# Second block of token features ahead of the second key panel; key panels used on two blocks in turn; chain squares and one turn moved by a product

## The chip, the cores and the metric

The kernel runs on the 8 NeuronCores of one Trainium2 chip in one launch. The time is that of the slowest core, in microseconds (us) of the device. TensorE (PE), VectorE (DVE), ScalarE (ACT) and GpSimd (POOL) of a core each work through their own list of instructions in order and wait for one another with semaphores; SyncE (SP) issues nearly all DMA transfers.

## The reference

One decoder layer over 512 tokens of 1024 features, in float32. What matters here:

```python
xn = rmsnorm(x, g_mix)
proj = xn @ w_in
(b_a, c_a, h_a, q, k, v, qi, ki, wi, qm, gate_logits) = jnp.split(proj, ...)
q = rmsnorm(q.reshape(B, T, N_HEADS, HEAD_DIM), q_norm_g)
k = rmsnorm(k.reshape(B, T, N_HEADS, HEAD_DIM), k_norm_g)
y_b = dsa_attention(q, k, v, qi, ki, wi) @ w_b_out
merged = gates[:, :, 0] * y_a + gates[:, :, 1] * y_b + gates[:, :, 2] * y_m
x = x + merged @ w_o
up = causal_dwconv(rmsnorm(x, g_ffn) @ w_up, conv_f_w)
gate, val = jnp.split(up, 2, axis=-1)
return x + (jax.nn.silu(gate) * val) @ w_down
```

`dsa_attention` scores every key with an indexer of 8 heads (`qi`, `ki`, `wi`), keeps the best 128 of each query and attends to these alone. `y_m` attends to 256 memory tokens.

## The kernel before, in words

Each core computes 64 of the 512 tokens to the end (with 4 tokens ahead of them, 68 rows), but keys, values and the indexer's keys of all 512 tokens, on every core again. All weights are streamed as 76 panels of at most 1 MB, in the order of their use, through a few buffers `raw`. Most matmuls are done in three terms: ScalarE writes the rounded high part of a panel (`whi`, L848), VectorE the remainder (`wlo`, L1045), and TensorE adds high x high, high x low and low x high (`product`, L1177 to L1179). The token features get the same treatment: `xn_hi` on ScalarE (L817), `xn_lo` on VectorE (L996). The first key panel is split in quarters (L838, L1036).

One list `steps`, made by `plan()`, sets the order on all engines: every engine walks through it and does its own part of each step. `product` adds a product of TensorE; `later(n, step)` puts a step behind the n-th product from now. SyncE's transfers stand in an order of their own, written out by hand (from L595), and land in about that order.

The opening: panels `("k", 0)` and `("k", 1)` hold 256 key columns each. A key product ("product", ("k", half, pair), part) is 24 matmuls of 256 columns for one block of 128 tokens, block 2 * pair + part, on panel `half`. Two of them fill a bank and complete a chain: ScalarE squares the bank (L706), scaled by the tokens' norm factors; VectorE sums by head (L907, L909); GpSimd takes the power of -1/2 and multiplies (L671, L676); VectorE applies it (`qn`, L1058, the step "chain norm"); TensorE transposes the result (L1196, "turn") and ScalarE copies it into `kT` (L763). The norm factors of the tokens come from a square on ScalarE (L805) and a power on GpSimd (L650). Here the blocks were taken in turn, each on both panels.

Then come the products of the indexer: queries (`qi`, panels 2 and 3), keys (`ki`, 24 matmuls of 512 columns), and the queries `q` (panels 4 and 5). `key factors` (L1407) spreads the norm factors over the keys, VectorE scales the key product with them (L915), ScalarE and VectorE write `k_stack` (L726, L917), and TensorE turns the indexer's queries (two turns, `qi_tok`) for `q_stack`. The first indexer score (L1421) needs both. The turns share two banks: a turn waits until the turn before the last has been read. After the products `v` and the top-k rounds come attention, the gates and the merge.

The merge: for each half of 512 columns, products `wa`, `wy` and `wm` are weighted with the gates and added by VectorE (L930, L934) into `merged`; a turn ("mg", half) transposes it, ScalarE copies the high part `mT_hi` (L791) and VectorE the low part `mT_lo` (L957), and the output products `wo` use both. VectorE adds them to x (L938), TensorE transposes x for the last part, the feed-forward layer, whose products follow one another to the end.

## Time and profile before

| | us |
|---|---|
| median of 3 runs (lowest, highest) | 312.33 (311.9, 315.57) |
| the profiled execution | 313.36 |
| its span, first to last instruction of the slowest core (7) | 311.6 |
| spans of all eight cores | 307.7 to 311.6 |
| TensorE busy on core 7 | 284.1 |
| VectorE busy on core 7 | 236.3 |

The profile records one execution, with start and length of each instruction and what each engine waited for. All times in it count from the first instruction of the core in question. The execution's own time holds some 1.8 us besides the span. The rows of the order of time give start, length, engine, line and operation with its shapes, and in brackets how long the engine had been idle and which instruction or transfer released it; "issue" means that the profile shows no releaser.

### The profile page before, as it was taken

The numbers are of one execution on the slowest core, as the hardware profiler recorded it, in microseconds if no ns is written. First come the engines' busy times: TensorE is split into PE (matmuls) and PEld (weight loads), VectorE is DVE, ScalarE is ACT, GpSimd is POOL, SyncE is SP. The second block draws the span as 40 slices with busy tenths as digits, with TensorE's granted clock in tenths as the row PEclk, the third lists the DMA queues.
The fourth block names the chain that finished last, engine by engine and source line by source line (L and its number), as shares of the span: only waits on it lengthen the run. The fifth ranks groups of instructions, "written<-read, shape, count | busy, mean of one in ns | idle before, by whom it ended". The sixth has DMA issues, their size and how long they took to land.

```text
span 311.6 us, 5181 instructions; the slowest of 8 cores (307.7 to 311.6 us)
## 1 busy us (share of the span) xinstructions
PE 284.1 (91%) x1970; PEld 215.5 (69%) x1970; DVE 236.3 (76%) x441; ACT 169.4 (54%) x287; POOL 25.9 (8%) x37
## 2 busy tenths in 40 slices
PE   0669999999999999999769999979999999999994
PEld 0569995799946996355436755646999887777731
DVE  1465798697689999999979788998576778766333
ACT  3467994885187136777289787653354335331001
POOL 2002752051001020000000000000000000000000
PEclk9999999999999999999997999999999999999999
DMA  6999979984038961999967999999999999999911
GB/s 157 243 296 326 309 281 303 312 302 143 0 135 300 290 223 45 344 326 308 348 247 259 304 321 327 341 349 337 341 337 339 336 328 349 331 336 343 341 61 34
DMA packets 13272, 85.29 MB, mean 274 GB/s; under 512 B 1532, under 2 KB 1660, under 8 KB 3904
## 3 DMA queue, kind: packets, MB, share of 16 engines
q1 hardware_dynamic: 12760, 83.83, 81.7%
q0 software_dynamic: 272, 1.05, 1.1%
q8 instruction: 16, 0.26, 0.3%
q10 hardware_dynamic: 216, 0.09, 0.1%
q14 instruction: 8, 0.07, 0.1%
HBM read 84.70 MB, written 0.26 MB: 273 GB/s over the span
## 4 chain that ended last, share of the span: by engine, by line
issue 38%; PE 36%; DVE 17%; DMA 4%; ACT 3%; SPq 1%; POOL 0%; POOLq 0%; ACTq 0%; DVEq 0%
PE bank L1177 6%; DVE wlo L1045 6%; PE bank L1179 6%; PE bank L1178 6%; PE bank L1499 6%; PE bank L1224 4%; DMA raw<-panel 4%; DVE work L1087 2%; ACT whi L848 2%; DVE m L1086 1%; PE bank L1250 1%; PE bank L1246 1%; PE bank L1251 1%; DVE taps L1148 1%; PE bank L1196 1%
## 5 line engine op out<-in xcount | busy, mean ns | idle before, releaser
L1045 DVE TENSOR_TENSOR wlo<-raw,whi 128x1024 fp32r<-128x1024 f32 (+1 forms) x96 | 110.9, 1200 | 18.1 <-ACT whi L848 17.6
L848 ACT ACTIVATE whi<-raw 128x1024 fp32r<-128x1024 f32 (+1 forms) x96 | 94.3, 1035 | 8.2 <-DMA raw<-panel 4.1
L1224 PE MATMUL bank<-x_t,raw 128*128 128x66 f32 x352 | 54.9, 251 | 0.2 <-DVE xo_lo L976 0.2
L1224 PEld LDWEIGHTS bank<-x_t,raw 128*128 128x128 f32 x352 | 51.9, 190 | 0.7 <-issue 0.7
L1177 PE MATMUL bank<-whi,xn_hi 128*128 128x256 f32 x128 | 38.5, 301 | 13.5 <-DVE wlo L1036 10.8
L1178 PE MATMUL bank<-whi,xn_lo 128*128 128x256 f32 x128 | 38.0, 297 | 0.0
L1179 PE MATMUL bank<-wlo,xn_hi 128*128 128x256 f32 x128 | 38.0, 297 | 0.0
L1177 PEld LDWEIGHTS bank<-whi,xn_hi 128*128 128x128 f32 x128 | 26.3, 205 | 14.4 <-issue 10.2
L1177 PE MATMUL bank<-whi,xo_hi 128*68 128x512 f32 (+2 forms) x96 | 35.6, 375 | 0.0
L1179 PE MATMUL bank<-wlo,xo_hi 128*68 128x512 f32 (+2 forms) x96 | 34.7, 364 | 0.0
L1178 PE MATMUL bank<-whi,xo_lo 128*68 128x512 f32 (+2 forms) x96 | 34.6, 364 | 0.0
L1178 PEld LDWEIGHTS bank<-whi,xn_lo 128*128 128x128 f32 x128 | 26.4, 206 | 0.2
L1179 PEld LDWEIGHTS bank<-wlo,xn_hi 128*128 128x128 f32 x128 | 26.2, 205 | 0.0
L833 ACT ACTIVATE silu<-conv 128x128 f32<-128x128 f32 x11 | 3.4, 310 | 36.2 <-DVE conv L1157 36.2
L1250 PE MATMUL bank<-whi,xo_lo 128*66 128x256 f32 x72 | 22.5, 312 | 0.0
L1246 PE MATMUL bank<-whi,xo_hi 128*66 128x256 f32 x72 | 22.5, 312 | 0.0
L1251 PE MATMUL bank<-wlo,xo_hi 128*66 128x256 f32 x72 | 20.3, 281 | 0.0
L1499 PE MATMUL bank<-raw,hid 128*64 128x512 f32 x88 | 20.2, 599 | 0.0
L671 POOL TENSOR_TENSOR c_stats<-c_stats,m_half 128x8 f32<-128x8 f32 (+3 forms) x8 | 15.2, 1900 | 57.9 <-DVE c_stats L909 57.9
L1177 PEld LDWEIGHTS bank<-whi,xo_hi 128*68 128x68 f32 (+1 forms) x96 | 13.6, 141 | 8.4 <-issue 2.2
L1177 PE MATMUL bank<-whi,memn_hi 128*128 128x256 f32 x64 | 18.5, 290 | 0.0
L1179 PEld LDWEIGHTS bank<-wlo,xo_hi 128*68 128x68 f32 (+1 forms) x96 | 13.5, 140 | 6.9 <-issue 0.4
(205 smaller groups left out, 506.2 us busy)
## 6 DMA issues: line engine op xcount, KB each, us to landing
raw<-panel SPq DMA_DIRECT2D x71, 1024.0 KB, 10.9
raw<-panel SPq DMA_DIRECT2D x4, 512.0 KB, 10.8
x_tok<-x SPq DMA_DIRECT2D x4, 512.0 KB, 17.6
raw<-panel SPq DMA_DIRECT2D x2, 592.0 KB, 21.7
x_feat<-x_features SPq DMA_DIRECT2D x1, 1024.0 KB, 16.0
mem_feat<-mem_features SPq DMA_DIRECT2D x1, 1024.0 KB, 10.6
mem_tok<-mem POOLq DMA_DIRECT2D x1, 1024.0 KB, 15.9
x_feat<-x_features SPq DMA_DIRECT2D x2, 256.0 KB, 5.6
```

The costliest lines, as they stand in the source:

```text
L671: pool.tensor_tensor(st[:, 16:16 + n], st[:, 8:8 + n], m_half[0:rows, 0:n], ALU.pow).then_inc(c_pow, 1)
L848: act.activation(whi[split_at[p] % N_SPLIT][:, sl], raw[place[p]][:, sl], ACT.Copy)\
L1045: dve.tensor_tensor(wlo[at][:, sl], raw[place[p]][:, sl], whi[at][:, sl], ALU.subtract)\
L1087: link(dve.match_replace(work[:, :], m8[:, :], src[:, :], FILL))
L1177: pe.matmul(o, a[0], b[0], start=start, stop=False)
L1178: pe.matmul(o, a[1], b[0], start=False, stop=False)
L1179: return pe.matmul(o, a[0], b[1], start=False, stop=stop)
L1224: return pe.matmul(ps[:, c * UPR:(c + 1) * UPR], w[:, k, c * P:(c + 1) * P], x2_t[:, k, :], start=start, stop=stop)
L1246: pe.matmul(tb[0:UPR, 0:COLS], x2_hi[:, k, :], w[0][:, k, :], start=k == 0, stop=False)
L1250: pe.matmul(tb[0:UPR, 0:COLS], x2_lo[:, k, :], w[0][:, k, :], start=False, stop=False)
L1251: last = pe.matmul(tb[0:UPR, 0:COLS], x2_hi[:, k, :], w[1][:, k, :], start=False, stop=k == KD - 1)
L1499: last = pe.matmul(s_bank[half][c * OWN:(c + 1) * OWN, :], hid[:, k0 + c, :], w[:, c, at], start=k0 == 0, stop=k0 == FT - 2)
```

## The change

Four edits, all of order: (1) SyncE loads the features of block 1 ahead of key panel 1, and ScalarE and VectorE prepare them ahead of that panel; (2) each key panel is used on two blocks in turn, panel 0 on blocks 0 and 1, panel 1 on blocks 0 and 1, then the same for blocks 2 and 3; (3) the squares and sums of a chain are a step "squares" of their own, put into the list by `chain` behind whatever steps and due turns follow the product that completes the bank; for the first key chain alone it is `later(1)`, so a product later; (4) the turn ("mg", 0) stands one product earlier.

```diff
--- before.py
+++ after.py
@@ -96,32 +96,38 @@
             agenda.remove(entry)
 
     def chain(key):
+        if key == ("k", 0, 0):
+            later(1, ("squares", key))
+        else:
+            add(("squares", key))
         later(2, ("chain norm", key))
         later(7 if key == ("k", 1, TB // 2 - 1) else 5 if key[0] == "k" else 4, ("turn", key))
 
     indexer = [("idx", h) for h in range(IH)]
     rounds = [("topk", r) for r in range(TOPK // 8)]
     add(("consts",), ("features", 0), ("split first", 0), ("split first", 1), ("features", 1))
-    add(*(("split first", q) for q in range(2, 4)), ("split", 1), ("split low", 1), ("features", 2),
+    add(*(("split first", q) for q in range(2, 4)), ("features", 2), ("split", 1), ("split low", 1),
         ("features", 3))
     for p, (kind, i) in enumerate(panels):
         if kind == "k":
 
-            for b in range(TB) if i == 0 else ():
-                for half in range(2):
-                    if (b, half) == (1, 0):
-                        add(("norm", 0), ("norm", 1))
-                    if (b, half) == (2, 0):
-                        add(("norm", 2), ("norm", 3), ("split", 2), ("split low", 2))
-                    if (b, half) == (2, 1):
-                        add(("features", 4), ("norm", TB))
-                    if (b, half) == (TB - 1, 0):
-                        add(("factors",), ("split", 3), ("split low", 3))
-                    if (b, half) == (TB - 1, 1):
-                        add(("split", N_SPLIT), ("split low", N_SPLIT))
-                    product("product", ("k", half, b // 2), b % 2)
-                    if b % 2 == 1:
-                        chain(("k", half, b // 2))
+            if i == 1:
+                continue
+            order = [(half, 2 * pair + b) for pair in range(TB // 2) for half in range(2) for b in range(2)]
+            for n, (half, b) in enumerate(order):
+                if n == 2:
+                    add(("norm", 0), ("norm", 1))
+                if n == 4:
+                    add(("norm", 2), ("norm", 3), ("split", 2), ("split low", 2))
+                if n == 5:
+                    add(("features", 4), ("norm", TB))
+                if n == 6:
+                    add(("factors",), ("split", 3), ("split low", 3))
+                if n == 7:
+                    add(("split", N_SPLIT), ("split low", N_SPLIT))
+                product("product", ("k", half, b // 2), b % 2)
+                if b % 2 == 1:
+                    chain(("k", half, b // 2))
             continue
         if (kind, i) == ("wo", 3):
             add(("turn", ("x2", 0)))
@@ -186,7 +192,7 @@
         elif kind in ("wa", "wm", "wy"):
             product("product", (kind, i), 0)
             if kind == "wm":
-                later(2 - i, ("turn", ("mg", i)))
+                later(1, ("turn", ("mg", i)))
             add(*low_last)
         elif kind == "wo":
             product("product", ("wo", i % 2), i // 2)
@@ -600,8 +606,8 @@
             sp.dma_start(first[:, 0:half, :], source[0][:, 0:half, :]).then_inc(first_landed, 16)
             load_features(1, slice(half * P, KD * P))
             sp.dma_start(first[:, half:KD, :], source[0][:, half:KD, :]).then_inc(raw_landed[0], 16)
+            load_features(2, slice(KD * P, KD * 2 * P))
             load_panel(1)
-            load_features(2, slice(KD * P, KD * 2 * P))
             load_features(3, slice(KD * 2 * P, KD * T))
             for i in range(3):
                 load_tokens(i)
@@ -663,7 +669,7 @@
                             pool.wait_ge(hi_done, hi_upto(p, piece))
                             pool.tensor_tensor(wlo[at][:, sl], raw[place[p]][:, sl], whi[at][:, sl], ALU.subtract)\
                                 .then_inc(lo_done["pool"], 1)
-                elif kind == "product" and step[1] in chain_of and step[2] == 1:
+                elif kind == "squares":
                     c = chain_of[step[1]]
                     _, n, rows = chain_shape(step[1])
                     st = c_stats[0:rows, c % 2, :]
@@ -847,7 +853,9 @@
                         sl = piece_slice(p, piece)
                         act.activation(whi[split_at[p] % N_SPLIT][:, sl], raw[place[p]][:, sl], ACT.Copy)\
                            .then_inc(hi_done, 1)
-                elif kind == "product":
+                elif kind == "squares":
+                    after_product(step[1], 1)
+                elif kind == "product" and step[1] not in chain_of:
                     after_product(step[1], step[2])
                 elif kind == "turn":
                     after_turn(step[1])
@@ -1044,7 +1052,9 @@
                             dve.wait_ge(hi_done, hi_upto(p, piece))
                             dve.tensor_tensor(wlo[at][:, sl], raw[place[p]][:, sl], whi[at][:, sl], ALU.subtract)\
                                .then_inc(lo_done["dve"], 1)
-                elif kind == "product":
+                elif kind == "squares":
+                    after_product(step[1], 1)
+                elif kind == "product" and step[1] not in chain_of:
                     after_product(step[1], step[2])
                 elif kind == "chain norm":
                     key = step[1]
```

What the diff doesn't show is how the single list moves. On VectorE, in the opening, `c_stats<-sq` are the sums of a chain and `qn` its normalisation. Before:

```order
12 L984 TENSOR_SCALAR n_stats<-n_stats 128x1 [waits norm_sum] x2
13 L907 TENSOR_REDUCE c_stats<-sq 128x8 [waits chain_sq]
14 L909 TENSOR_SCALAR c_stats<-c_stats 128x8 [waits dve_step]
15 L907 TENSOR_REDUCE c_stats<-sq 128x8 [waits chain_sq]
16 L909 TENSOR_SCALAR c_stats<-c_stats 128x8 [waits dve_step]
17 L984 TENSOR_SCALAR n_stats<-n_stats 128x1 [waits norm_sum] x2
18 L1045 TENSOR_TENSOR wlo<-raw,whi 128x592 [waits weight_hi_done] x2
19 L1058 TENSOR_TENSOR qn<-bank,c_stats 128x512 [waits chain_rstd]
```

The same place in the changed kernel, whose line numbers are higher by 6 to 10:

```order
12 L992 TENSOR_SCALAR n_stats<-n_stats 128x1 [waits norm_sum] x2
13 L915 TENSOR_REDUCE c_stats<-sq 128x8 [waits chain_sq]
14 L917 TENSOR_SCALAR c_stats<-c_stats 128x8 [waits dve_step]
15 L1068 TENSOR_TENSOR qn<-bank,c_stats 128x512 [waits chain_rstd]
16 L915 TENSOR_REDUCE c_stats<-sq 128x8 [waits chain_sq]
17 L917 TENSOR_SCALAR c_stats<-c_stats 128x8 [waits dve_step]
18 L992 TENSOR_SCALAR n_stats<-n_stats 128x1 [waits norm_sum] x2
19 L1053 TENSOR_TENSOR wlo<-raw,whi 128x592 [waits weight_hi_done] x2
```

The normalisation of the first chain moved from behind the split of panel 2 to between the sums of the first and the second chain.

On TensorE, behind the indexer's key product (`xn_lo,whi` are its last matmuls), `qn` is the turn of the third key chain and `qi_tok` are the two turns of the indexer's queries. Before:

```order
267 L1179 MATMUL bank<-xn_lo,whi 40x512
268 L1177 MATMUL bank<-whi,xo_hi 68x512
...
279 L1179 MATMUL bank<-wlo,xo_hi 68x512
280 L1196 MATMUL bank<-ident,qn 128x128 x4
281 L1196 MATMUL bank<-ident,qi_tok 32x68 x8
282 L1177 MATMUL bank<-whi,xo_hi 68x512
```

In the changed kernel:

```order
267 L1189 MATMUL bank<-xn_lo,whi 40x512
268 L1206 MATMUL bank<-ident,qn 128x128 x4
269 L1187 MATMUL bank<-whi,xo_hi 68x512
...
280 L1189 MATMUL bank<-wlo,xo_hi 68x512
281 L1206 MATMUL bank<-ident,qi_tok 32x68 x8
282 L1187 MATMUL bank<-whi,xo_hi 68x512
```

The third chain's turn moved ahead of the 12 matmuls of the first query product; the query turns kept their place.

On TensorE in the merge, `merged` is the turn ("mg", 0), `ya` belongs to the product ("wa", 1), `yb` to ("wy", 1) and `ym` to ("wm", 1). Before:

```order
949 L1179 MATMUL bank<-wlo,ya_hi 68x512
950 L1177 MATMUL bank<-whi,yb_hi 68x512
...
961 L1179 MATMUL bank<-wlo,yb_hi 68x512
962 L1196 MATMUL bank<-ident,merged 128x68 x4
963 L1177 MATMUL bank<-whi,ym_hi 68x512
```

In the changed kernel:

```order
949 L1189 MATMUL bank<-wlo,ya_hi 68x512
950 L1206 MATMUL bank<-ident,merged 128x68 x4
951 L1187 MATMUL bank<-whi,yb_hi 68x512
...
962 L1189 MATMUL bank<-wlo,yb_hi 68x512
963 L1187 MATMUL bank<-whi,ym_hi 68x512
```

The turn moved ahead of the 12 matmuls of ("wy", 1). With it VectorE's `mT_lo` moved ahead of one weight split and of the merge of ("wy", 1), and ScalarE's `mT_hi` ahead of one weight copy.

## Rows read from the trace of the kernel before

**Rows 1.** Cores: span and mean granted TensorE clock of cores 0, 2 and 7.

```profile
core 0: 311.0 us, clock 0.988
...
core 2: 308.4 us, clock 0.994
...
core 7: 311.6 us, clock 0.993
```

**Rows 2.** The page, part 1: busy us, share of the span, instructions (core 7).

```profile
PE 284.1 (91%) x1970; PEld 215.5 (69%) x1970; DVE 236.3 (76%) x441; ACT 169.4 (54%) x287; POOL 25.9 (8%) x37
```

**Rows 3.** Order of time, TensorE, core 7: start us, us, engine, line, operation [idle before <- releaser].

```profile
19.36 0.58 PE L1177 MATMUL bank<-whi,xn_hi 128*128 128x256 f32 x1 [2.74 <-DVE wlo L1045]
...
24.22 0.28 PE L1178 MATMUL bank<-whi,xn_lo 128*128 128x256 f32 x1
...
30.13 0.28 PE L1177 MATMUL bank<-whi,xn_hi 128*128 128x256 f32 x1
```

**Rows 4.** Order of time, ScalarE, core 7, 16 to 41 us.

```profile
16.99 2.00 ACT L848 ACTIVATE whi<-raw 128x1024 fp32r<-128x1024 f32 x2 [3.56 <-DMA raw<-panel]
19.17 2.45 ACT L817 ACTIVATE xn_hi<-x_feat,cst 128x128 fp32r<-128x128 f32 x8 [0.18 <-DMA x_feat<-x_features]
...
38.07 1.29 ACT L848 ACTIVATE whi<-raw 128x592 fp32r<-128x592 f32 x2
...
40.62 2.01 ACT L848 ACTIVATE whi<-raw 128x1024 fp32r<-128x1024 f32 x2 [0.53 <-DMA raw<-panel]
```

**Rows 5.** Order of time, TensorE, core 7, 54.9 to 59.6 us.

```profile
56.54 0.41 PE L1196 MATMUL bank<-ident,qi_tok 68*32 68x68 f32 x4 [0.54 <-ACT kT L763]
...
59.57 0.40 PE L1421 MATMUL bank<-k_stack,q_stack 96*68 96x512 f32 x1
```

**Rows 6.** Order of time, TensorE, core 2.

```profile
24.20 0.28 PE L1177 MATMUL bank<-whi,xn_hi 128*128 128x256 f32 x1
...
54.95 0.41 PE L1196 MATMUL bank<-ident,qi_tok 68*32 68x68 f32 x4 [1.35 <-ACT kT L763]
```

**Rows 7.** Order of time, TensorE, core 0.

```profile
57.52 0.41 PE L1196 MATMUL bank<-ident,qi_tok 68*32 68x68 f32 x4 [1.33 <-ACT kT L763]
```

**Rows 8.** Order of time, VectorE, core 7, 31 to 53 us.

```profile
31.48 0.69 DVE L907 TENSOR_REDUCE c_stats<-sq 128x8 f32<-128x512 f32 x1 [0.99 <-ACT sq L706]
...
41.71 2.36 DVE L1045 TENSOR_TENSOR wlo<-raw,whi 128x1024 fp32r<-128x1024 f32 x2 [0.29 <-ACT whi L848]
...
52.81 0.68 DVE L915 TENSOR_TENSOR rl<-bank,rl 32x512 f32<-32x512 f32 x1
```

**Rows 9.** Order of time, ScalarE, core 7, the third chain's copy into kT.

```profile
55.80 0.69 ACT L763 ACTIVATE kT<-bank,cst 128x512 f32<-128x512 f32 x1 [0.99 <-PE bank L1196]
```

**Rows 10.** Order of time, GpSimd, core 7, 32 to 70 us.

```profile
32.45 1.64 POOL L671 TENSOR_TENSOR c_stats<-c_stats,m_half 128x8 f32<-128x8 f32 x1
...
34.94 1.61 POOL L650 TENSOR_TENSOR n_stats<-n_stats,m_half 128x1 f32<-128x1 f32 x2
...
64.63 4.36 POOL L671 TENSOR_TENSOR c_stats<-c_stats,m_half 68x8 f32<-68x8 f32 x1 [15.78 <-DVE c_stats L909]
```

**Rows 11.** Order of time, TensorE, core 7, the merged half's transposes.

```profile
198.83 0.40 PE L1177 MATMUL bank<-whi,yb_hi 128*68 128x512 f32 x1
...
206.74 0.41 PE L1177 MATMUL bank<-whi,mT_hi 128*68 128x512 f32 x1 [1.95 <-issue]
```

**Rows 12.** Order of time, VectorE, core 7, 199 to 216 us.

```profile
199.09 0.69 DVE L934 TENSOR_TENSOR merged<-merged,gates 68x512 f32<-68x512 f32 x1
...
206.16 0.43 DVE L957 SCALAR_TENSOR_TENSOR mT_lo<-bank,mT_hi 128x272 fp32r<-128x272 f32 x1
...
210.98 4.64 DVE L1045 TENSOR_TENSOR wlo<-raw,whi 128x1024 fp32r<-128x1024 f32 x4
215.53 0.68 DVE L938 TENSOR_TENSOR x<-x,bank 68x512 f32<-68x512 f32 x1
```

**Rows 13.** Order of time, TensorE, core 7, the first transposes of x.

```profile
216.65 0.41 PE L1196 MATMUL bank<-ident,x 68*128 68x68 f32 x4
```

## The prediction

> **What bounds the kernel now.** I read the cores first: core 7 sets the time with a span of 311.6 us, core 0 follows with 311.0 and core 2 has 308.4 [rows 1]. The page gives the bound: TensorE is busy for 91% of the span [rows 2], so a change must shorten or move one of its few idle stretches. I then followed its order of time on three cores, and behind each idle stretch the engine named as its releaser.
>
> The first stretch is the opening. Behind block 0 on the first key panel TensorE idles 2.74 us and starts again at 19.36, when VectorE has split the second key panel [rows 3]. That panel reached ScalarE at 16.99, and the features of block 1 only at 19.17 [rows 4]. From 19.36 the 23 matmuls up to 24.22 start every 0.211 us (256 columns at the 1.2 GHz level); the 50 from there to 30.13 start every 0.118 us (the 2.4 GHz level) [rows 3]. Block 2 begins at 30.13.
>
> The second stretch decides whether an earlier opening is worth anything. On core 7 the last turn of the indexer queries waits until 56.54 for ScalarE's copy into kT, and the first indexer score starts at 59.57, 3.03 later [rows 5]. Core 2 is a natural experiment: its TensorE was already inside block 2 at 24.20, 5.9 us ahead of core 7, yet its last query turn started at 54.95, after 1.35 us of waiting for the same copy [rows 6]. Only 1.6 us of the 5.9 were left. Core 0, the second slowest, waits 1.33 us there [rows 7]. So behind block 3 another chain limits: panel 4 lands, VectorE splits it, and with three splits, two normalisations and four mask operations in a row VectorE reaches the key product's scaling at 52.81, 11.1 us after the split began at 41.71 [rows 8]. ScalarE then copies k_stack and is free for kT at 54.81; on core 7 it waits 0.99 us more, until 55.80, for TensorE's turn [rows 9]. Behind the first score the cores run alike: 311.6 - 59.6 = 252.0 us on core 7; with 3.03 added to the turns, 308.4 - 58.0 = 250.4 on core 2 and 311.0 - 60.5 = 250.5 on core 0.
>
> **The opening.** Nothing is added or removed: the same 192 key matmuls, transfers and copies are reordered. The block 1 features (512 KB) pass the second panel (1 MB) on SyncE's queue. The pair's last byte stays where it was, so the panel arrives when the features used to, 2.2 us later (19.17 for 16.99), and becomes usable at 19.36 + 2.2 = 21.5. Until then TensorE now has block 1 on the first panel: 24 matmuls, 2.8 us at the faster and 5.1 us at the slower pitch, from 16.6 on, so to between 19.4 and 21.7. Then two products of 2.84 on the second panel: block 2 starts at 27.2 to 27.4 instead of 30.13, up to 2.9 us earlier. ScalarE and VectorE copy the same things in another order and finish block 2 and 3 features as before, so nothing there is late at 27.2.
>
> What is late next: the kT copy. Its chain hangs on the landing of panel 4 and on VectorE's 11.1 us, both unchanged (the same operations stand between, two only trade places). The turn of the third chain moves ahead of the first query product, 12 matmuls or 2.8 us, so it is out of the way on every core; the last query turn then waits for kT alone. On core 7 that takes the 0.99 us away; on cores 0 and 2, which already wait for the copy, nothing. TensorE's gain of 2.9 shows up as a wait of over 2 us before that turn. Term: core 7 -1.0, core 0 zero.
>
> **The squares a product later.** Where VectorE used to reduce both first chains (the second at 31.48 [rows 8]) it now normalises the first chain in between, and that waits for GpSimd's power and multiply, which before ended at about 32.5, when the next power began [rows 10]. The second reduction thus moves to about 33.15, 1.67 later, and with it GpSimd's next power and the two token factors behind it, which ended at 34.94 + 1.61 = 36.55 and will end at 38.2 [rows 10]. The squares of chain three need them, and now stand ahead of ScalarE's copy of panel 3, which began at 38.07 [rows 4]. Behind them queue the copies of panels 3 and 4 and, through them, the 11.1 us chain. Squares and copy of panel 3 change places at no cost, but start 0.1 late; the first copy into kT, 0.69 long as the one in [rows 9], now also stands ahead of the copy of panel 4, which however waited 0.53 us for its panel until 40.62 [rows 4]. That is 0.1 + 0.7 - 0.5 = 0.3 at most, and less where the panel lands late: I take +0.2 on every core, by the 1.64 us power row. The bounds: -0.5, if the 0.53 us before the copy of panel 4 were not its landing and go, and +2.7, if the power takes 4.36 us as in the row at 64.63 instead of 1.64 [rows 10]. The later squares of the query and memory chains I take at nothing: at least one indexer or top-k step stands between each reduction and its normalisation, and TensorE's turns for them come a product later still; the cover is gone if a power there takes longer than such a step.
>
> The row at 64.63 ran beside a stream of VectorE operations with two operands in SBUF. The Trainium skill ("SBUF — State Buffer", section "Who interferes with whom") says that such an operation shuts out a GpSimd operation that reads SBUF until it ends, and that the one issued first wins. By this rule the moved power, issued just ahead of a weight split, would run its 1.6 us and only its successors would wait; if it is issued behind, it costs what the second rival below costs. The trace agrees with the rule as far as the two lengths go, 1.64 and 4.36.
>
> **The merged turn.** The transposes of the first merged half pass one product of 12 matmuls: from behind ("wy", 1) to ahead of it, to 198.83 [rows 11]. Its operand is only there at 199.09 + 0.69 = 199.78, as VectorE is behind [rows 12]. So TensorE waits about 1.1 us there, with two products and the copies for them queued behind: a cost of +1.1. In exchange VectorE's low half of the transposed tile comes right after the third product's merge, near 203.0, and not behind another split and two merges at 206.16 [rows 12]. TensorE's wait for it, which ends at 206.74 after 1.95 us [rows 11], goes entirely: by then two products have ended, at 205.7, so the output product starts 1.0 earlier. Part is given back: the addition into x at 215.53 comes directly behind four weight splits on VectorE [rows 12] and moves by only 0.2 to 0.3, to about 215.25, ending at 215.9; TensorE reaches the transposes of x at 215.65 instead of 216.65 [rows 13] and starts them at about 216.1. Term: -0.5 on every core; bounds -1.0 (nothing given back) and +1.1 (the wait is paid and the old one stays). Behind it TensorE leads again, so the term reaches the end.
>
> **Sum.** Core 7: 311.6 - 1.0 + 0.2 - 0.5 = 310.3. Core 0: 311.0 + 0.2 - 0.5 = 310.7, which becomes the slowest. The profiled execution took 313.36, 1.8 more than its span, so it would become 312.5: 0.9 less. The median of the runs shown is 312.33, 1.0 below that execution; I take the same 0.9 off it: 311.4 us.
>
> **The rivals.**
> - *The opening's gain passes.* All cores keep the 2.9 us: -2.9 - 0.5 against 312.33 gives 308.9 us. For it: TensorE is the busiest engine. Against: core 2 lost 4.3 of its 5.9 us at the kT copy. Chance 0.10.
> - *GpSimd makes the third chain late.* At about 34.1 on core 7 the moved power meets the split of the third panel and takes 4.36 instead of 1.64 us. The squares, and through ScalarE's order the copies of panels 3 and 4, come 2.7 late; this decides as soon as GpSimd's factors end clearly behind 38.07. Core 0 then has 311.0 + 2.7 - 0.5 = 313.2, 1.6 above today's slowest: 313.9 us, slower. For it: rows of both lengths. Against: the long one needed a VectorE list without a gap, and here its list has waits. Chance 0.20.
> - *The merged turn's wait is not repaid.* If VectorE is later still, the new wait of 1.1 stays beside most of the old one, and with -0.5 from the opening it cancels: 312.9 us. For it: VectorE already ends this merge 0.95 us behind the place of the new turn [rows 11, 12]. Against: the low half leaves its place behind three operations. Chance 0.16.
> - My forecast has 0.54. That the order does not change as told is excluded by the rows of the order itself.
>
> **The numbers.** The forecast's own range is 310.2 to 312.6. The first rival lies just below 309 and the second ends near 314; I leave out half of each, and take 309.0 to 313.8. A measurement of this kernel tells about 2%, 6.2 us, from no change. The first rival ends 3.4 below, the second 1.6 above; only a mechanism I have not seen reaches either bound: faster 0.02, same 0.95, slower 0.03.
>
> **What would show it.** Right: on core 7 TensorE starts block 2 near 27; its last query turn waits over 2 us for kT and runs near 55.7; first score near 58.8; the wait at the merged turn near 1.1 with none before the output product. Wrong: the last query turn earlier than 54.5 on core 7 (first rival), the third chain's squares on ScalarE after 39 (second), TensorE still idle before the output product (third).

## The result, and the profile of the changed kernel

| | before | changed |
|---|---|---|
| median of 20 runs (us) | 312.43 | 315.64 |
| the profiled execution | 313.36 | 315.62 |
| its spans, lowest and highest core | 307.7, 311.6 | 306.6, 313.8 |

The time is 1.0065 of the kernel before, 95% interval 1.0043 to 1.0086: 2.0 us slower, where I had forecast 0.9 faster. Nine of the 20 runs of the changed kernel took 327 to 331 us, with two to six cores at a mean granted clock near 0.90; the ratios, here and below, leave such runs out, and the medians do not (without them it is 314.5).

The cores of the changed kernel, with the granted clock, against [rows 1]:

```profile
core 0: 313.8 us, clock 0.984
...
core 7: 306.6 us, clock 0.998
```

Core 7, the slowest before, is now the fastest by 2.6 us, and the one with the highest mean clock; core 0 is the slowest. Of the 7.2 us between the two, 3.9 are there before panel 4 is copied (ScalarE begins it at 40.77 on core 0 and at 36.85 on core 7), 1.9 arise at the last query turn, and 1.4 behind the first score. The place that concerns the change is the query turn. The order of time of TensorE on core 0, with the last query turn (before: [rows 7]):

```profile
51.40 0.40 PE L1206 MATMUL bank<-ident,qi_tok 68*32 68x68 f32 x4
57.58 0.63 PE L1206 MATMUL bank<-ident,qi_tok 68*32 68x68 f32 x4 [5.78 <-ACT kT L769]
57.97 0.68 PE L1187 MATMUL bank<-whi,xo_hi 128*68 128x512 f32 x1
58.44 0.63 PE L1188 MATMUL bank<-whi,xo_lo 128*68 128x512 f32 x1
58.87 0.63 PE L1189 MATMUL bank<-wlo,xo_hi 128*68 128x512 f32 x1
...
61.79 0.40 PE L1187 MATMUL bank<-whi,xo_hi 128*68 128x512 f32 x1
...
62.49 0.40 PE L1431 MATMUL bank<-k_stack,q_stack 96*68 96x512 f32 x1
```

The same on core 7 (before: [rows 5]):

```profile
50.76 0.40 PE L1206 MATMUL bank<-ident,qi_tok 68*32 68x68 f32 x4
53.67 0.41 PE L1206 MATMUL bank<-ident,qi_tok 68*32 68x68 f32 x4 [2.52 <-ACT kT L769]
53.89 0.43 PE L1187 MATMUL bank<-whi,xo_hi 128*68 128x512 f32 x1
54.16 0.39 PE L1188 MATMUL bank<-whi,xo_lo 128*68 128x512 f32 x1
...
56.71 0.39 PE L1431 MATMUL bank<-k_stack,q_stack 96*68 96x512 f32 x1
```

From the turn to the first score core 7 needs 3.04 us, as every core did before; core 0 needs 4.91. The matmuls of the second query product start every 0.43 us on core 0 and every 0.23 on core 7. The busy time by stretch tells why. Core 0 (columns: stretch, busy us and count of PE, PEld, DVE, ACT, POOL, then granted clock, DMA share, GB/s):

```profile
50.00:52.00 2.00, 1.80 (x11) 1.00 (x9) 0.21 (x1) 0.00 (x0) 1.92 (x2) 1.00 1.01 324
52.00:54.00 2.00, 0.00 (x0) 0.00 (x0) 1.90 (x4) 0.00 (x0) 0.91 (x1) 1.00 0.98 348
54.00:56.00 2.00, 0.00 (x0) 0.00 (x0) 1.43 (x3) 0.47 (x1) 0.00 (x0) 0.72 0.98 324
56.00:58.00 2.00, 0.42 (x5) 0.42 (x5) 0.68 (x1) 1.93 (x5) 0.00 (x0) 0.50 0.94 358
58.00:60.00 2.00, 2.00 (x7) 1.16 (x6) 0.86 (x2) 1.91 (x4) 0.00 (x0) 0.50 0.99 410
60.00:62.00 2.00, 2.00 (x6) 1.05 (x5) 1.84 (x2) 2.00 (x4) 0.00 (x0) 0.57 0.27 111
62.00:64.00 2.00, 2.00 (x15) 1.74 (x14) 2.00 (x3) 2.00 (x5) 0.00 (x0) 1.00 0.01 2
```

While TensorE of core 0 waits, the granted clock falls to 0.50, the 1.2 GHz level, and it stays there through most of the product behind the wait. On core 7 all stretches there read 1.00. The clock fell on seven of the eight cores, with waits of 3.93 to 5.78 us (on cores 2 and 3 only 0.2 to 0.3 us after the wait had ended); there 5.3 to 6.3 us pass between the start of the third copy into kT and the first score, on core 7 and on all cores before 3.76 to 3.78. The two go together without exception in the profiles of the kernel before, of the changed one and of the ten runs below outside the call on a slower clock, 96 cores in all: where the clock was low between the last query turn and the first score (18 cores), 4.5 to 5.6 us lie between the two, elsewhere 3.0 to 3.1. It is no matter of one execution either: the mean granted clock of all cores in the eleven runs behind the ratio is 0.987, and of the kernel before, in the calls below, 0.992. That is 1.6 us of full clock per core (an estimate, 0.005 of 310 us).

The wait itself is longer than I had thought, and VectorE's order of time on core 0 shows where that comes from (before, on core 7: [rows 8]):

```profile
41.87 2.36 DVE L1053 TENSOR_TENSOR wlo<-raw,whi 128x1024 fp32r<-128x1024 f32 x2 [1.42 <-ACT whi L854]
44.14 0.68 DVE L1068 TENSOR_TENSOR qn<-bank,c_stats 128x512 f32<-128x512 f32 x1
...
45.60 4.62 DVE L1053 TENSOR_TENSOR wlo<-raw,whi 128x1024 fp32r<-128x1024 f32 x4
52.03 0.69 DVE L1068 TENSOR_TENSOR qn<-bank,c_stats 128x512 f32<-128x512 f32 x1 [1.82 <-POOL c_stats L682]
...
54.82 0.68 DVE L923 TENSOR_TENSOR rl<-bank,rl 32x512 f32<-32x512 f32 x1
```

GpSimd on core 0, the power that VectorE waits for (a power of the same shape took 1.64 us when no split ran beside it, [rows 10]):

```profile
45.70 6.01 POOL L677 TENSOR_TENSOR c_stats<-c_stats,m_half 128x8 f32<-128x8 f32 x1 [4.16 <-DVE c_stats L917]
```

The normalisation of the third chain used to stand between the second and third of these four split pieces. It now stands ahead of them. The four run without a gap, and the power of the fourth chain, begun 0.10 us behind the first of them, ends 1.5 us behind the last. VectorE waits 1.82 us, and from the split of panel 4 to the scaling of the key product pass 12.95 us, where it was 11.1.

What answers to [rows 3, 4] in the opening: ScalarE of core 7, with panel 1, and the third chain's squares:

```profile
15.06 2.00 ACT L854 ACTIVATE whi<-raw 128x1024 fp32r<-128x1024 f32 x2 [0.16 <-DMA raw<-panel]
...
34.09 0.82 ACT L712 ACTIVATE sq<-bank,n_stats 128x256 f32<-128x256 f32 x2
34.81 1.28 ACT L854 ACTIVATE whi<-raw 128x592 fp32r<-128x592 f32 x2
...
36.85 2.01 ACT L854 ACTIVATE whi<-raw 128x1024 fp32r<-128x1024 f32 x2 [0.18 <-DMA raw<-panel]
```

And TensorE of core 7: the start of block 2, and in the merge the new wait at the turn and the output product (before: [rows 3, 11]):

```profile
25.30 0.28 PE L1187 MATMUL bank<-whi,xn_hi 128*128 128x256 f32 x1
...
195.29 0.43 PE L1206 MATMUL bank<-ident,merged 68*128 68x68 f32 x4 [0.92 <-DVE merged L942]
...
201.14 0.40 PE L1187 MATMUL bank<-whi,mT_hi 128*68 128x512 f32 x1
```

The quantities on the way to the first score, as means over the eight cores of one profiled execution, each from the starts of the rows named (panel 4 is ScalarE's copy of it, "scaling" is VectorE's `rl<-bank,rl`, kT the third copy, all in us):

| | panel 4 | scaling | kT | wait at last query turn | that turn | first score | from there to the end |
|---|---|---|---|---|---|---|---|
| before | 39.77 | 52.18 | 54.46 | 0.97 | 55.20 | 58.23 | 251.02 |
| changed | 38.39 | 52.45 | 54.47 | 4.61 | 55.21 | 59.98 | 250.66 |

So the first score is 1.75 later: 1.38 earlier by the arrival of panel 4, 1.65 later between it and the scaling, 0.26 earlier up to kT, and 1.75 later between kT and the score. The last three are differences within each profile, and they are firm: from panel 4 to the scaling pass 12.2 us before (13.1 on cores 3 and 5) and 14.05 on all eight cores now. The first is not so firm. The kernel with the merged turn alone, whose opening is that of before, has panel 4 at 38.11 and its first score at 56.98, so one execution differs from another by as much. From panel 4 to the end the changed kernel is 2.8 longer, and the mean span of its runs (below) only 1.4 to 1.7; I estimate from this that panel 4 does come 1.1 to 1.4 us earlier, but no run shows it by itself.

The stretch behind the first score has two levels, 250.4 and 252.0 before, 249.9 and 251.4 now, and they go with the clock too. On core 7 of the kernel before, in attention, behind a wait of 2.25 us (columns as above):

```profile
164.00:166.00 2.00, 2.00 (x7) 1.11 (x6) 2.00 (x3) 1.96 (x7) 0.00 (x0) 0.54 0.92 291
166.00:168.00 2.00, 2.00 (x7) 1.02 (x5) 1.79 (x5) 1.87 (x2) 0.00 (x0) 0.61 0.58 238
```

The clock is low there, 105 us behind the first score, on cores 1, 5 and 7 before and on 0 to 3 now, and these are the cores with the longer stretch; the others have their low stretch some 12 us earlier, or none.

### The profile page after: what moved, and what is told of

It reads as the page before. It is cut to its first block, busy times and chain, and to the rows that moved or that the text cites. A ratio compares the mean times of both kernels' runs of the same rounds, so it can differ in the third digit from the quotient of the medians.

```text
span 313.8 us, 5181 instructions; the slowest of 8 cores (306.6 to 313.8 us)
## 1 busy us (share of the span) xinstructions
PE 284.8 (91%) x1970; PEld 215.2 (69%) x1970; DVE 236.9 (75%) x441; ACT 169.1 (54%) x287; POOL 29.4 (9%) x37
## 3 DMA queue, kind: packets, MB, share of 16 engines
q0 software_dynamic: 272, 1.05, 0.8%
## 4 chain that ended last, share of the span: by engine, by line
issue 38%; PE 24%; DVE 18%; DMA 8%; SPq 5%; ACT 3%; POOL 3%; POOLq 0%; ACTq 0%; DVEq 0%
DMA raw<-panel 8%; DVE wlo L1053 7%; PE bank L1509 6%; PE bank L1234 4%; PE bank L1187 3%; PE bank L1188 3%; PE bank L1189 3%; POOL c_stats L677 3%; SPq L589 2%; DVE work L1097 2%; ACT whi L854 2%; SPq L597 2%; DVE m L1096 1%; PE bank L1260 1%; PE bank L1261 1%
## 5 line engine op out<-in xcount | busy, mean ns | idle before, releaser
L1234 PE MATMUL bank<-x_t,raw 128*128 128x66 f32 x352 | 54.9, 251 | 0.2 <-DVE xo_lo L984 0.2
L1188 PE MATMUL bank<-whi,xo_lo 128*68 128x512 f32 (+2 forms) x96 | 35.3, 371 | 0.0
L677 POOL TENSOR_TENSOR c_stats<-c_stats,m_half 128x8 f32<-128x8 f32 (+3 forms) x8 | 20.3, 2542 | 60.4 <-DVE c_stats L917 60.4
```

The lines of the kernel that those rows point to most:

```text
L677: pool.tensor_tensor(st[:, 16:16 + n], st[:, 8:8 + n], m_half[0:rows, 0:n], ALU.pow).then_inc(c_pow, 1)
L1188: pe.matmul(o, a[1], b[0], start=False, stop=False)
L1234: return pe.matmul(ps[:, c * UPR:(c + 1) * UPR], w[:, k, c * P:(c + 1) * P], x2_t[:, k, :], start=start, stop=stop)
```

## The experiments

Theory C: the long wait lets TensorE's clock fall, and that costs. Theory G: the power behind four splits costs. Each kernel was timed beside the kernel before on the same chip in five rounds. "Mean span" is the mean over all eight cores and all compared runs (standard error 0.1 to 0.3 us); it varies less than the slowest core's time. It was 308.4 to 308.7 for the kernel before in these calls, and 310.1 for the changed kernel, which ran in a call of its own.

**The merged turn alone.**

```diff
--- before
-                later(2 - i, ("turn", ("mg", i)))
+                later(1, ("turn", ("mg", i)))
```

> The kernel before with one edit of the four: the turn of the first merged half stands one product earlier. Everything up to the first indexer score is as before. If my merged term is right, the stretch from the first indexer score to the end shortens from 250.4 (or 252.0) us to 249.9 (or 251.5) and the time is 0.5 below the kernel before, ratio 0.998. Rival (the new wait at the turn is not repaid): the stretch does not shorten, ratio 1.000 to 1.003.

Measured: 311.45 us against 312.38, ratio 0.9962 (0.9937 to 0.9986), 1.2 us less; mean span 307.4 against 308.4. From the first score to the end 250.0 to 250.1 us on four cores and 251.6 to 251.7 on four, where it was 250.4 to 250.5 or 252.0. TensorE on core 7, the new wait and the output product that has none any more:

```profile
196.03 0.44 PE L1196 MATMUL bank<-ident,merged 68*128 68x68 f32 x4 [0.93 <-DVE merged L934]
...
201.88 0.40 PE L1177 MATMUL bank<-whi,mT_hi 128*68 128x512 f32 x1
```

The edit is worth its 0.4 to 0.5 us in the profile; the interval holds that, and its middle is larger, which no row explains.

**TensorE kept busy in the wait.**

```diff
--- changed, do_product
+                        if (kind, part) == ("q", 0):
+                            own_rows(ps, slice(0, 512), x, p, start=True, stop=True)
                         last = own_rows(ps, slice(0, 512), x, p, start=part == 0, stop=part == 1)
```

> The changed kernel, with the 12 matmuls of the first query product issued twice (the second pass starts its sum afresh, so nothing changes in what is computed): 2.8 us more work for TensorE, all of it ahead of the last query turn, where it waits 5.8 us on core 0. Theory C (the long wait itself costs nothing, the fall of TensorE's clock to 1.2 GHz behind it costs 1.5 to 2.5 us): with a wait of 2 to 3 us the clock stays at 2.4 GHz on all cores, as it did on core 7 behind a wait of 2.52, the first score comes 3.8 us behind the start of the third copy into kT instead of 5.3 to 6.3, and the kernel is 1.5 to 2 us FASTER than the changed one although it does more: near 312.5. Rival G (only VectorE's wait for GpSimd's power matters): copies into kT and first score where they were, time as the changed kernel, near 314.5. Rival W (TensorE's work sets the time): 2.8 later, 317.

Measured: 313.56 us against 312.38, ratio 1.0018 (0.9989 to 1.0048); mean span 308.6, 1.5 less than the changed kernel with 2.8 us of matmuls more. TensorE on core 0:

```profile
54.60 0.40 PE L1206 MATMUL bank<-ident,qi_tok 68*32 68x68 f32 x4
56.67 0.41 PE L1206 MATMUL bank<-ident,qi_tok 68*32 68x68 f32 x4 [1.66 <-ACT kT L769]
56.88 0.43 PE L1187 MATMUL bank<-whi,xo_hi 128*68 128x512 f32 x1
57.15 0.39 PE L1188 MATMUL bank<-whi,xo_lo 128*68 128x512 f32 x1
...
59.70 0.40 PE L1433 MATMUL bank<-k_stack,q_stack 96*68 96x512 f32 x1
```

The turn still waits for kT, the wait is 1.66 instead of 5.78, and the product behind it runs at the fast pitch. The clock still fell on two cores, behind waits of 1.88 and 2.38. Theory C holds, though not that the clock stays on every core; W is out, and G alone too, since the power took 6.0 us here. Of the 1.9 us by which the first score is earlier than in the changed kernel (58.07 on the mean), 1.2 lie between kT and the score, where the clock acts; the other 0.7 come with the arrival of panel 4, which differs from one execution to another.

**The third chain's normalisation back between the splits.**

```diff
--- changed, chain
-        later(2, ("chain norm", key))
+        later(3 if key == ("k", 0, 1) else 2, ("chain norm", key))
```

> The changed kernel with the normalisation of the third chain put back between the two halves of the weight splits on VectorE (where it stood before the change). Theory G: the power that began with a run of four splits and took 6.01 us finds a gap after two and takes 2.7 as before; VectorE's wait of 1.8 us for it goes, and the scaling of the key product comes 11.1 us behind the split of panel 4 instead of 12.95; kT is 1.8 us earlier. TensorE's wait falls from 4-6 to 2-4 us; by theory C its clock falls on fewer cores, or for the shorter stretch of 3.4 us. Together 2 to 3.5 below the changed kernel: 311 to 312.5. Rival (the power is not what is waited for): power still near 6, time unchanged, 314.5.

Measured: 312.73 us against 312.38, ratio 0.9985 (0.9951 to 1.0018); mean span 307.5. VectorE and GpSimd on core 4:

```profile
41.05 2.35 DVE L1053 TENSOR_TENSOR wlo<-raw,whi 128x1024 fp32r<-128x1024 f32 x2
43.31 0.68 DVE L1068 TENSOR_TENSOR qn<-bank,c_stats 128x512 f32<-128x512 f32 x1
43.91 2.35 DVE L1053 TENSOR_TENSOR wlo<-raw,whi 128x1024 fp32r<-128x1024 f32 x2
46.36 0.69 DVE L1068 TENSOR_TENSOR qn<-bank,c_stats 128x512 f32<-128x512 f32 x1
...
49.11 0.68 DVE L923 TENSOR_TENSOR rl<-bank,rl 32x512 f32<-32x512 f32 x1
...
41.16 3.74 POOL L677 TENSOR_TENSOR c_stats<-c_stats,m_half 128x8 f32<-128x8 f32 x1 [3.56 <-DVE c_stats L917]
```

The power ends in the second run of splits, 3.74 and not the 2.7 that I had written, and VectorE waits for it 0.1 us at most; from its split of panel 4 (37.91) to the scaling are 11.2 us again, and from ScalarE's copy of panel 4 12.3 on all eight cores, for 14.05. Theory G holds as well. In the kernel before, the same power beside the same two splits took 2.7 us on six cores, ending 0.4 behind them, and 3.7 on two; why it takes the one or the other is open. The clock fell on six cores, behind waits of 2.34 to 3.77; core 3, the slowest:

```profile
55.76 0.63 PE L1206 MATMUL bank<-ident,qi_tok 68*32 68x68 f32 x4 [2.84 <-ACT kT L769]
56.15 0.68 PE L1187 MATMUL bank<-whi,xo_hi 128*68 128x512 f32 x1
...
61.31 0.62 PE L1431 MATMUL bank<-k_stack,q_stack 96*68 96x512 f32 x1
```

**Both causes away at once** (the two edits above together).

> The changed kernel with both suspected causes taken away: the third chain's normalisation back between the weight splits (VectorE's wait for the 6.0 us power goes) and the first query product issued twice (2.8 us of extra matmuls that fill TensorE's wait, so that its clock is held). If the two causes are separate and add up, the first score comes near 56.5 on the mean of the cores (59.98 in the changed kernel; 58.07 and 57.73 with one cause gone each) with 3.8 us behind the copy into kT on all cores, and the time is 310.5 to 311.5, below the kernel before although it carries 12 matmuls more. Rival (one cause contains the other, or TensorE's extra work now shows): 312.3 to 313.5, no better than either alone.

Measured: 312.80 us against 312.94, ratio 0.9978 (0.9944 to 1.0013); mean span 307.4. In the profile it is as the first theory has it: first score at 55.78 on the mean, 250.4 us from there to the end, no fall of the clock on any core ahead of it. From panel 4 to the first score the profiles give 21.6 us for the changed kernel, 20.4 with the matmuls, 19.5 with the normalisation and 18.3 with both: there the two gains, 1.2 and 2.1, add up to the 3.3. The time is the rival's all the same. Against the changed kernel the mean span falls by 1.5 (matmuls), 2.6 (normalisation) and 2.7 (both; 3.0 if the kernel before, 0.3 slower in this call, is taken off), so the gains of the runs are 1.1 to 1.4 short of their sum. Six of eight cores no longer wait at the query turn, and the extra matmuls delay TensorE there, but by 0.2 us on the mean, too little to explain it. The profiled execution, 309.88, is the second fastest of its twelve. Where the rest goes is open.

**The masks out of the chain.** VectorE's four mask operations stood ahead of the scaling, though nothing needs them before the indexer's first result. Together with the normalisation moved back:

```diff
--- changed (with the normalisation moved back)
-                add(("causal",))
...
             if kind == "q":
-                add(*behind_turns)
+                add(*([("causal",)] if i == 0 else []), *behind_turns)
```

> The changed kernel with two moves on VectorE: the third chain's normalisation back between the splits, and the four mask operations (2.1 us) from ahead of the scaling of the key product to behind the copies into q_stack, where they are needed no earlier. If VectorE's chain from panel 4 to the scaling is what the first score hangs on (12.95 us now, 11.1 before, 9.0 here), kT comes 3.9 us earlier than in the changed kernel, TensorE waits under 2.5 us before the last query turn, the clock stays, and the time is 308 to 309.5, 3 to 4 below the kernel before. Rival (the time hangs on the arrival of the weights behind it): the first score is earlier but the stretch from it to the end grows by the same, 311.5 to 312.5.

Measured: 310.55 us against 312.38, ratio 0.9914 (0.9883 to 0.9945). The same kernel in a later call:

> The same kernel as e5_both once more, for the comparison on one chip with the version that has the masks in VectorE's gap: again 0.991 of the kernel before, stretch from first score to end about 252.

Measured: 310.21 against 312.95, ratio 0.9917 (0.9889 to 0.9945), 2.6 us faster than the kernel before. In the second profile the scaling starts at 48.05 on the mean, TensorE waits 0.10 at the last query turn, the first score is at 53.97, 4.26 earlier than before, and 252.1 us remain to the end: 1.1 of them are given back. The masks alone:

> The same kernel as e4_masks once more, on a chip with the clock granted in full if it is one (the changed kernel with only the masks moved behind q_stack). The power still takes 6.0 us and VectorE waits 1.8 us for it: scaling of the key product 12 us behind ScalarE's start on panel 4 (14.05 in the changed kernel, 12.3 with the normalisation back, 10.15 with both). TensorE's wait falls to about 2.5 us on the mean and its clock falls on some cores: 311.5 to 312.5. Rival (the masks alone were what counted in the version with both moves): 310.3.

Measured: 312.38 against 312.94, ratio 0.9981 (0.9956 to 1.0006); the power took 6.0 us and the clock fell on three cores. With neither move 1.0065, with the normalisation 0.9985, with the masks 0.9981, with both 0.9915: each is worth 0.8%, and together 1.5%.

**The masks in VectorE's gap.** They are issued between the scaling and the low half of k_stack, where VectorE waited 1.35 us:

```diff
--- changed (with the normalisation moved back), VectorE, after the product ("ki",)
                     dve.tensor_tensor(rl[0:ID, 0, :], ps[0:ID, :], rl[0:ID, 1, :], ALU.mult).then_inc(ki_scaled, 1)
+                    dve.wait_ge(pool_const, 8)
+                    dve.wait_ge(pos_landed, 16)
+                    link(dve.tensor_scalar(far[:, :], far[:, :], pos[:, 0:1], None, ALU.add))
...
                     dve.wait_ge(ki_hi, 2)
```

> The same kernel as e7_gap once more, beside the others of this call: in the call before, the kernel before itself took 319.9 us, with a granted clock of 0.81 in long stretches of every core, so TensorE came later to the last query turn in all versions and nothing there was waited for. If the clock is granted in full here, the expectation stands: first score near 54.2 on the mean of the cores; the masks cost nothing and the stretch to the end is 249.9 or 251.4: 308.5 to 309.5, against 310.5 for the version with the masks behind q_stack. Rival: stretch near 252, 310.5.

Measured: 310.54 us against 312.95, ratio 0.9929 (0.9891 to 0.9966). VectorE on core 4:

```profile
47.14 0.67 DVE L922 TENSOR_TENSOR rl<-bank,rl 32x512 f32<-32x512 f32 x1
47.74 0.47 DVE L925 TENSOR_SCALAR far<-far,pos 68x512 f32<-68x512 f32 x1
...
49.16 0.69 DVE L928 TENSOR_TENSOR far<-far,work 68x512 f32<-68x512 f32 x1
49.88 0.68 DVE L930 TENSOR_TENSOR k_stack<-rl,k_stack 32x512 fp32r<-32x512 f32 x1
50.59 0.43 DVE L960 TENSOR_TENSOR q_stack<-bank,q_stack 32x272 fp32r<-32x272 f32 x1
```

VectorE's two gaps ahead of k_stack and q_stack take them: the low half of k_stack starts 2.74 us behind the scaling, where it was 2.04, and q_stack where it did. The stretch behind the first score is back at 250.4 on the mean, and the mean span is 305.2 against 306.0 with the masks behind q_stack. The time did not follow: the slowest core lies 3.1 above the mean here and 2.3 there. Why its cores lie further apart is open; the two versions can't be told apart by their times.

**The masks in the kernel before.** The same move, nothing else.

> The same kernel as e6_before_gap once more (the kernel before with only the four masks moved). Theory 1: only the waits of 0.5 to 1.3 us ahead of the last query turn go, 311.1 to 311.8. Rival: the masks alone give what the version with both moves gave, 309.5.

Measured: 312.11 against 312.95, ratio 0.9988 (0.9956 to 1.0020). This is 0.4 us less, where 0.5 to 1.3 was expected; the interval holds either. TensorE waits 0.54 at the last query turn on all cores; the first score is at 56.86, about where the kernel with the merged turn alone has it. The rival's 309.5 is out. The gain of the version with both moves is not the masks' alone: TensorE has to be there early to use the earlier kT, and the reordered opening brings it there.

**The old order of the transfers.** Key panel 1 ahead of the features of block 1, with the new order of the products.

```diff
--- changed, SyncE (ScalarE and VectorE prepare in the same order)
-            load_features(2, slice(KD * P, KD * 2 * P))
             load_panel(1)
+            load_features(2, slice(KD * P, KD * 2 * P))
```

> The same kernel as e9_load once more (the changed kernel with the transfers and preparation of block 1's features and key panel 1 in the old order). On the chip of the call before it was the slowest of the four (1.007 of before) with no fall of the clock ahead of the first score. Theory D: block 2 and the arrival of panel 4 come later together, since the panel's buffer or the squares ahead of it on ScalarE depend on TensorE's key products, so the early opening IS worth something up to the scaling of the key product: scaling later than in the changed kernel by 1 to 2.5 us, 315 to 316.5 although the clock does not fall. Theory C alone: scaling at the same time as in the changed kernel, no fall of the clock, 312.5 to 314.

Measured: 314.76 against 312.95, ratio 1.0057 (1.0027 to 1.0087); mean span 309.7. TensorE on core 7 waits for the features of block 1:

```profile
18.57 0.36 PE L1187 MATMUL bank<-whi,xn_hi 128*128 128x256 f32 x1 [3.98 <-DVE xn_lo L1004]
```

The scaling comes at 53.37 on the mean, 0.9 later than in the changed kernel, the waits at the query turn are 0.70 to 1.05, and the clock falls on no core behind that wait. It falls in the opening instead, around the wait for block 1, on cores 0, 5 and 7, and the mean granted clock of its runs is 0.989, between the changed kernel's 0.987 and the 0.992 of before: this edit wins back about half of that clock, and not all of it. The measured time lies just below theory D's range and above C's. So neither theory is decided here. From panel 4 to the scaling pass 14.05 us on all cores, as in the changed kernel; the 0.9 are the arrival of panel 4, and one profile of each kernel differs by more than that in the arrival of a transfer. Whether the new order brings panel 4 forward, and by which resource, is not settled.

**A call on a slower clock.** Four of these kernels ran first on a chip that granted 0.81 of the clock for long stretches, where the kernel before took 319.93 us. Expected and measured:

> As the version with both moves on VectorE, but the four mask operations (2.05 us) stand between the scaling of the key product and the low half of k_stack, where VectorE waits 1.35 us for ScalarE and then 0.7 us more ahead of q_stack. If what that version gave back behind the first score (1.4 us on the mean of the cores, with new waits of 0.4 us ahead of later indexer scores) came from the masks standing ahead of the next weight splits, the masks now cost nothing: first score near 54.2 on the mean of the cores, stretch from there to the end back at 249.9 or 251.4 (mean 250.7 in the changed kernel), time 308.5 to 309.5. Rival (the stretch grew because TensorE now runs ahead of VectorE or of the weights there, whatever stands where): first score near 54.2, stretch near 252, time 310.5 as in that version.

319.34, ratio 0.9994 (0.9959 to 1.0029).

> The kernel before, with only the four mask operations moved behind the scaling of the key product. VectorE's chain from panel 4 to the scaling shrinks from 11.1-12.2 to 9-10 us. Theory 1 (my reading of the trace before: that chain, through kT, sets the first score): the waits of 0.5 to 1.3 us ahead of the last query turn go and nothing more, since TensorE is right behind: 0.5 to 1.3 below the kernel before, 311.1 to 311.8. Rival (the gain of the version with both moves is that of the masks alone, the reordered opening has no part in it): 3 below the kernel before, 309.5.

320.57, ratio 1.0003 (0.9970 to 1.0037).

> The changed kernel with the four masks moved behind q_stack, the third chain's normalisation left where the change put it. VectorE still has four splits in a row, so GpSimd's power still takes 6.0 us and VectorE still waits 1.8 us for it; the scaling comes 10.9 us behind the split of panel 4 instead of 12.95. TensorE's wait falls from 4.6 (mean) to 2.5, its clock falls on about half of the cores. 311.5 to 312.5. Rival (with the masks gone the 1.8 us wait goes too or the clock never falls): 310.5, as with both moves.

319.56, ratio 0.9973 (0.9940 to 1.0006).

> The changed kernel with the transfers and the preparation in the old order: key panel 1 ahead of the features of block 1, the new order of the products kept. TensorE has nothing to do between block 0 on the first panel and the features of block 1, which land some 2.2 us later, so it idles there as before, and block 1 on the first panel then runs where in the changed kernel it has already ended: block 2 starts near 28 instead of near 25 (mean of the cores 24.8 in the changed kernel). TensorE then arrives 3 us later at the last query turn, which kT holds until the same time: the wait there is 1.5 to 2.5 instead of 4.6, and the clock falls on few cores. By theory C (the early arrival is worth nothing and costs the clock) this undone half of the opening makes the kernel no slower: 312.5 to 314. Rival (the early block 2 is worth something in the end): 315.5 to 317.

322.13, ratio 1.0070 (1.0034 to 1.0105). With TensorE slower in the opening, its waits at the last query turn were 0 to 0.65 us in all four, so that a later or an earlier kT hardly changed when TensorE went on (the power took 6.0 us in two of them all the same); the versions that profit from an early kT gained nothing there.

## Why the prediction was wrong

- *The cap by the copy into kT: right.* Block 2 starts at 24.74 on the mean of the cores, where it was 27.57, and the last query turn still follows kT. All of the opening's gain became a wait. That the turn stands at 55.21, where it was 55.20, is luck: see panel 4 below.
- *"TensorE's gain of 2.9 shows up as a wait of over 2 us": the step that failed.* I priced that wait at nothing because it replaced work that had only come earlier. It lets the clock fall on seven of eight cores, and the 12 matmuls behind it run at 1.2 GHz: 1.75 us on the mean, 1.9 on the slowest core. The one core whose clock held gained 5.0 us of span, but not by that alone: its kT came 2.9 earlier, with panel 4, and 2.1 lie behind the first score, where its clock was low before and is not now. The trace before had shown the pitch at either level [rows 3], and no rival asked what a longer wait does to it. That the cores ran alike behind the first score was a misreading of the same kind: 252.0 against 250.4 was the price of a low clock in attention. The Trainium skill ("TensorE: Matmul & The Clock Gate", section "HAM oscillation — how this bites in real kernels") describes this: waits between groups of matmuls throttle the clock, and each next group starts slow. The trace agrees, with 0.50 in the stretches behind the wait, and so does the kernel that is faster with matmuls added.
- *"VectorE's 11.1 us unchanged, two only trade places": failed too.* The place traded was the only gap in a run of splits. I had this mechanism as the second rival, at the third chain, and looked for it there (at that place the power took 1.64 us again, begun at 33.10 on core 0); the third chain's squares run at 37.19 on core 0 and 34.09 on core 7, ahead of the sign at 39. It came at the fourth chain, with 6.01 us where my longest row had 4.36, and a wait of 1.82. What I missed is how long the run of splits would be: I had the two orders before me and priced the move of the first chain's normalisation only. By the Trainium skill ("SBUF — State Buffer", section "Who interferes with whom") a VectorE operation with two operands in SBUF shuts out a GpSimd operation that reads SBUF. The trace agrees that the power is held up: 1.64 us with no split beside it; 3.74 where the run of splits that it began with had two pieces, 6.01 where it had four, and in both cases it ended 1.5 us behind that run. It does not tell when the power is let through: 2.7 us on most cores of the kernel before, in a run of two pieces as well.
- *The arrival of panel 4: 1.4 us earlier on the mean of the profile, not unchanged.* With the later scaling it cancels, so that kT is where I had put it, by luck. How much of the 1.4 is the change and how much the one execution is open (1.1 to 1.4 us by the estimate above). Panel 1 too came at 15.06 on core 7, not near 19.17, and block 2 there at 25.30, not 27.2.
- *The merged turn: right, in place and size.* A wait of 0.92 instead of 1.1, none ahead of the output product, 0.5 us of the stretch; the third rival is out.
- *The sum.* Forecast for the mean of the cores between the terms for cores 0 and 7: -0.3 to -1.3. Left out: +1.75 by the clock. The first score moved from 58.23 to 59.98 and the stretch behind it by -0.4.

## What to carry to other kernels

A wait of TensorE is not free because the same work was merely done earlier: it can cost the clock of the matmuls behind it, here 1.75 us for a wait grown by 3.6. Before an operation moves, look at what it separated; a gap in VectorE's run of two-operand splits was what let a GpSimd power through. And an opening that is made faster pays only with the next chain shortened too: the same change, with the normalisation put back and the masks out of the chain, is 2.6 us faster than the kernel before instead of 2.0 slower.

## What the runs showed of the hardware

- The length of the wait alone doesn't tell whether the clock falls: at this same turn it fell behind 1.88 us (core 7, first product issued twice) and 2.34 us (core 6, normalisation back), and not behind 2.08 us (core 2 of the former) or 2.52 us (core 7 of the changed kernel). Behind 3.42 us it did not fall either, at an earlier turn (core 2 of the kernel before, 43.45). A forecast from these rows can give it a chance and a price, no more.
- A power of 128x8 on GpSimd took 1.64 to 6.01 us by what VectorE did beside it.
- In the kernel before and in the changed one the stretch behind the first score was 1.5 us longer on just those cores whose clock was low for 3.4 us in attention, 105 us behind that score.
- A kernel with 12 matmuls more was 1.5 us shorter on the mean of the cores.
- One chip granted 0.81 of the clock in long stretches to every kernel, and there the gain of 0.7% that the same kernel (masks in VectorE's gap) showed in another call was gone.
